# A streamed transformer trunk on eight cores: weight loads, modulation sums and attention steps in another order

**Profiler page.** How to read it: one execution, slowest core, us unless ns; L and a number is a source line. 1 busy time by engine, 2 the same in 40 slices (tenths; PEclk the granted TensorE clock), 3 DMA queues, 4 the chain that set the end, 5 groups by cost and what they waited for, 6 DMA issues and landing times. The chain is left out here.

```text
span 500.4 us, 7870 instructions; the slowest of 8 cores (490.9 to 500.4 us)
## 1 busy us (share of the span) xinstructions
PE 464.4 (93%) x3225; PEld 267.6 (53%) x3225; DVE 276.3 (55%) x589; ACT 156.5 (31%) x367; POOL 33.7 (7%) x21
## 2 busy tenths in 40 slices
PE   9999998799999479899999999999989989999993
PEld 3388864476768423333344445557764367777430
DVE  1499925887987355434656763228773416533503
ACT  5344332343522300323243340051215143333411
POOL 0000000000110000000000001005570000000100
PEclk9999999788888758788899999999999989999998
DMA  8999999999899997999999999999999999999500
GB/s 251 320 330 311 286 322 331 346 337 322 259 334 340 338 346 268 301 354 315 346 333 344 342 329 344 327 330 338 337 344 323 341 337 333 337 338 335 193 0 21
DMA packets 22809, 153.67 MB, mean 307 GB/s; under 512 B 2677, under 2 KB 3885, under 8 KB 4342
## 3 DMA queue, kind: packets, MB, share of 16 engines
q1 hardware_dynamic: 20896, 151.27, 90.0%
q10 hardware_dynamic: 1878, 1.91, 1.7%
HBM read 152.89 MB, written 0.27 MB: 306 GB/s over the span
## 5 line engine op out<-in xcount | busy, mean ns | idle before, releaser
L1265 DVE CUSTOM_DVE_ANT_0 ada_buf<-ada_buf,cact,prm 128x1024 f32<-128x1024 f32 x96 | 119.2, 1279 | 28.0 <-DMA ada_buf<-ada_w 28.0
L950 PE MATMUL psum<-raw,h_f 128*98 128x512 f32 x208 | 100.0, 636 | 0.4 <-ACT h_f L622 0.3
L1470 DVE SCALAR_TENSOR_TENSOR taps<-psum,prm,taps 128x96 f32<-128x96 f32 (+1 forms) x176 | 38.7, 292 | 65.1 <-ACT taps L780 65.1
L950 PEld LDWEIGHTS psum<-raw,h_f 128*98 128x98 f32 x208 | 35.6, 176 | 54.2 <-issue 53.5
L1110 PE MATMUL psum<-raw,h_f 128*64 128x256 f32 x480 | 56.0, 386 | 0.0
L1110 PEld LDWEIGHTS psum<-raw,h_f 128*64 128x64 f32 x480 | 33.5, 138 | 18.4 <-issue 3.5
L780 ACT ACTIVATE taps<-psum,prm 128x96 f32<-128x96 f32 (+1 forms) x88 | 29.6, 416 | 31.2 <-PE psum L1083 15.8
L488 POOL TENSOR_TENSOR diag<-ident,mod 128x512 f32<-128x512 f32 x8 | 11.0, 1378 | 396.3 <-PE psum L885 156.5
L1101 PE MATMUL psum<-raw,h_f 128*32 128x128 f32 x960 | 30.2, 279 | 0.4 <-ACT h_f L622 0.4
L869 PE MATMUL psum<-w_hi,hk_hi 128*128 128x512 f32 x64 | 30.4, 475 | 0.0
L1101 PEld LDWEIGHTS psum<-raw,h_f 128*32 128x32 f32 x960 | 25.7, 111 | 6.3 <-issue 5.9
(11 more groups left out here) (149 smaller groups left out, 564.6 us busy)
## 6 DMA issues: line engine op xcount, KB each, us to landing
raw<-w_halves SPq DMA_DIRECT2D x94, 1024.0 KB, 20.7
ada_buf<-ada_w SPq DMA_DIRECT2D x48, 1024.0 KB, 15.7
xt<-x_win SPq DMA_DIRECT2D x2, 1024.0 KB, 7.5
bias<-rel_scratch ACTq DMA_DIRECT2D x2, 294.0 KB
x<-x_loc ACTq DMA_DIRECT2D x1, 392.0 KB
prm<-params ACTq DMA_DIRECT2D x1, 320.5 KB, 10.0
out<-xn SPq DMA_DIRECT2D x2, 128.0 KB, 2.3
maskt<-key_mask ACTq DMA_DIRECT2D x1, 196.0 KB
```

The lines of the kernel that those rows point to most:

```text
L950: last = M(psum[0:t, bank], h_f[:, k, 0:t], raw_half(h)[:, cols], start=(k == 0), stop=(k == DK - 1))
L1265: op = V.tensor_tensor_reduce(place[:, j], place[:, j], cact[:], 1.0, col("ada_b", mod_at(layer, part, m)), ALU.mult, ALU.add, mod_col(lay ...
L1470: op = V.scalar_tensor_tensor(out=tap, in0=psum[:, TR_AT[c % 2], t_in * j + back:t_in * j + back + t], scalar=col("ff", w), in1=tap, op0=A ...
```

**Timings so far.**

- device time, three runs: 497.86, 499.74, 499.85 us
- the profiled execution: 502.23 us
- its span, slowest core (core 2): 500.4 us, clock 0.919
- spans of cores 0 to 7: 490.9, 494.2, 500.4, 496.9, 490.9, 496.6, 496.1, 498.9 us
- TensorE busy (core 2): 464.4 us, 93%
- VectorE busy: 276.3 us, 55%
- ScalarE busy: 156.5 us, 31%
- DMA: 153.67 MB, mean 307 GB/s

**Reference program.**

```python
for layer in range(2):
    mod = silu(c) @ ada_w[layer] + ada_b[layer]          # 6 vectors of 1024
    sh1, sc1, g1, sh2, sc2, g2 = split(mod, 6)
    h = rmsnorm(x, norm_g[layer, 0]) * (1 + sc1) + sh1
    y = diff_attention(h) if layer == 0 else conformer_conv(h)
    x = x + g1 * y
    h = rmsnorm(x, norm_g[layer, 1]) * (1 + sc2) + sh2
    x = x + g2 * conv_ffn(h)                             # 1024 -> 2 x 2816 -> 1024
return rmsnorm(x, final_g)

# diff_attention: q, k, v = split(h @ w_in); 8 heads, two softmax maps per head (64 wide),
#   p = softmax(q0 k0) - lam * softmax(q1 k1); o = rmsnorm(p @ v) * (1 - 0.2); o @ w_out
# conformer_conv: GLU(h @ w_pw1), causal depthwise conv of 31 taps, layernorm, silu, @ w_pw2
# conv_ffn: h @ w_up, causal depthwise conv of 3 taps, silu(g) * val, @ w_down
```

**Modification.** SyncE's list of loads, the places of the sums in VectorE's list, the order of steps on ScalarE and TensorE in the attention, and some warming matmuls. Nothing is computed in another way.

The loads: v's halves and the later weight halves come earlier, the units later.

```diff
             load_half("q", 0, 1)
+            load_after("v", 0, 0, ("k", 0, 0))
+            load_half("q", 1, 0)
             load_units(8)
-            load_half("q", 1, 0)
-            load_units(9)
-            load_after("v", 0, 0, ("k", 0, 0))
             load_half("q", 1, 1)
-            load_units(10)
             load_after("v", 0, 1, ("k", 0, 1))
-            load_units(11, 12, 13)
+            load_units(9, 10, 11, 12)
...
             for n in (5, 6):
                 for half in range(2):
                     sp.wait_ge(o_mm, HEADS)
                     load_half("up0", n, half)
-                load_units(n + 28)
+                load_units(n + 23)
             load_after("up0", 7, 0, ("o", 0, 0))
             load_after("up0", 7, 1, ("o", 1, 0))
-            load_units(35)
             load_after("up0", 8, 0, ("o", 0, 1))
             load_after("up0", 8, 1, ("o", 1, 1))
-            load_units(36)
             for n in range(ATT_CHUNKS + SLOTS, len(CHUNKS)):
...
                     load_half(*CHUNKS[n], half)
-                if n <= ATT_CHUNKS + SLOTS + 6:
-                    load_units(37 + n - ATT_CHUNKS - SLOTS)
-                if CHUNKS[n][0] == "up1" and CHUNKS[n][1] < 3:
-                    load_units(44 + CHUNKS[n][1])
+                if n <= ATT_CHUNKS + SLOTS + 13:
+                    load_units(30 + n - ATT_CHUNKS - SLOTS)
+                if CHUNKS[n][0] == "up1" and CHUNKS[n][1] < 4 and CHUNKS[n][1]:
+                    load_units(43 + CHUNKS[n][1])
```

VectorE's order, from the end of the attention to the conformer:

```diff
             mix(7)
             gain_of(1)
+            summed(21)
+            summed(22)
+            o_norm(0)
+            o_turned(0)
             summed(23)
+            o_norm(1)
+            o_turned(1)
             summed(24)
             summed(25)
-            summed(26)
-            o_norm(0)
-            o_turned(0)
-            summed(27)
-            o_norm(1)
-            o_turned(1)
-            summed(28)
-            summed(29)
...
             residual(0, LOCAL, [END_OF["o", c] for c in range(2)])
             norm(1)
-            summed(30)
-            up_dve(0, LOCAL, {c: [(summed, 31 + c)] for c in range(UPS)})
+            summed(26)
+            up_dve(0, LOCAL, {c: [(summed, 27 + c)] for c in range(UPS)})
             gain_of(2)
+            summed(38)
+            summed(39)
+            gain_of(3)
+            summed(40)
+            summed(41)
+            residual(1, T_CONV, [END_OF["dn0", DOWNS - 1]] * 2)
+            norm(2)
             summed(42)
             summed(43)
-            gain_of(3)
-            residual(1, T_CONV, [END_OF["dn0", DOWNS - 1]] * 2)
-            norm(2)
```

```diff
+        Q_AT = (TR_AT[0], MOD_AT)
...
-            keep_clock(3, 2)
+            keep_clock(1, 2)
             for m in range(4):
                 tile_squares(m)
-            keep_clock(1, 2)
...
             queries(0)
             queries(1, [(turn_q, 0)])
-            v_half(0, 0, [[(logits, 0), (turn_q, 1)], [(logits, 1)], [(turn_p, 0)], [(logits, 2)]])
-            v_half(0, 1, [[(turn_p, 1)], [(logits, 3)], [(turn_p, 2)], [(logits, 4)]])
-            v_half(1, 0, [[(turn_p, 3)], [(logits, 5)], [(gate_0, 0), (turn_p, 4)], [(logits, 6)]])
-            v_half(1, 1, [[(turn_p, 5), (gate_0, 1)], [(logits, 7)], [(turn_p, 6)],
-                          [(attend, 0), (attend, 1), (attend, 2), (attend, 3)]])
-            turn_p(7)
+            logits(0)
+            v_half(0, 0, [[(turn_q, 1), (logits, 1)], [(turn_p, 0)], [(logits, 2)], [(turn_p, 1)]])
+            v_half(0, 1, [[(logits, 3)], [(turn_p, 2)], [(logits, 4)], [(turn_p, 3)]])
+            v_half(1, 0, [[(logits, 5)], [(gate_0, 0), (turn_p, 4)], [(logits, 6)], [(turn_p, 5)]])
+            v_half(1, 1, [[(gate_0, 1), (logits, 7)], [(turn_p, 6)], [(turn_p, 7), (attend, 0), (attend, 1)],
+                          [(attend, 2), (attend, 3)]])
...
                     if c:
                         turn(c - 1)
+                    if c in beside and kind == "p1":
+                        sum_taps(beside[c])
...
-            ups("p1", 4, T_CONV, "p1", READY[2], {2: 0})
+            ups("p1", 4, T_CONV, "p1", READY[2], {3: 0})
             sum_taps(1)
...
-            keep_clock(4, RES_AT[0])
+            keep_clock(2, RES_AT[0])
             tile_sum(0, sum_mm)
-            keep_clock(3, RES_AT[0])
+            keep_clock(2, RES_AT[0])
```

More of the change, by code:

```diff
@@ L400, in _ @@
             load_half("q", 0, 1)
+            load_after("v", 0, 0, ("k", 0, 0))
+            load_half("q", 1, 0)
             load_units(8)
-            load_half("q", 1, 0)
-            load_units(9)
-            load_after("v", 0, 0, ("k", 0, 0))
             load_half("q", 1, 1)
-            load_units(10)
             load_after("v", 0, 1, ("k", 0, 1))
-            load_units(11, 12, 13)
+            load_units(9, 10, 11, 12)
             load_after("v", 1, 0, ("k", 1, 0))
-            load_units(14, 15)
+            load_units(13)
+            load_after("o", 0, 0, ("q", 0, 0))
+            load_units(14)
+            load_after("o", 1, 0, ("q", 0, 1))
+            load_units(15)
             load_after("v", 1, 1, ("k", 1, 1))
             load_units(16)
-            load_after("o", 0, 0, ("q", 0, 0))
+            load_after("o", 0, 1, ("q", 1, 0))
             load_units(17)
-            load_after("o", 1, 0, ("q", 0, 1))
-            load_units(18)
+            load_after("o", 1, 1, ("q", 1, 1))
             load_after("up0", 0, 0, ("v", 0, 0))
-            load_units(19)
-            load_after("o", 0, 1, ("q", 1, 0))
+            load_units(18, 19)
+            load_after("up0", 0, 1, ("v", 0, 1))
             load_units(20)
[L421 to L424, removed]
             load_after("up0", 2, 0, ("v", 1, 0))
-            load_units(24)
+            load_units(21, 22)
             sp.wait_ge(logit_mm, 2 * HEADS)
             load_half("up0", 1, 0)
+            load_units(23)
+            load_half("up0", 1, 1)
+            load_units(24)
+            load_after("up0", 2, 1, ("v", 1, 1))
             load_units(25)
[L430 to L433, removed]
             load_after("up0", 3, 0, ("v", 1, 1))
-            load_units(29)
+            load_units(26)
             load_half("up0", 3, 1)
-            load_units(30)
-            load_units(31)
             load_half("up0", 4, 0)
+            load_units(27)
             load_half("up0", 4, 1)
-            load_units(32)
             for n in (5, 6):
@@ L519, in load_table, with hi_pieces @@
                 A.activation(sm(TABLE), ones[:, 0:1], function).then_inc(act_step, own.tick())
+            def hi_pieces(h, pieces):
+                act.wait_ge(*half_ready(h))
+                for piece in pieces:
+                    cols = piece_of(piece)
+                    A.activation(hi_of(h)[:, cols], raw_half(h)[:, cols], ACT.Copy).then_inc(hi_done, 1)
             def hi(h):
@@ L525, in hi @@
                     act.wait_ge(half_used, SPLIT[NUMBER[h] - HI_BUFS] + 1)
[L526 to L532, removed]
+                A.activation(hi_of(h)[:], raw_half(h), ACT.Copy).then_inc(hi_done, 4 if h < 4 else 1)
             def inverse_rms(dst, src, ln, eps, n, k, t, done):
@@ L559, in _ @@
             A.activation(rstd[:], rstd[:], ACT.Exp, scale=-0.5).then_inc(rstd_ready, 1)
-            hi(HALF["k", 0, 0])
+            hi_pieces(HALF["k", 0, 0], (0, 1))
             def tile_high(m):
@@ L591, in tile_of @@
                 tile_local(m)
-            tile_of(0)
+            tile_high(0)
+            hi_pieces(HALF["k", 0, 0], (2, 3))
+            tile_local(0)
             act.wait_ge(rel_mm, 1)
@@ L634, in q_evacuate @@
                 act.wait_ge(half_used, END_OF["q", c])
-                A.activation(xn[0:LOCAL, S * c:S * (c + 1)], psum[0:LOCAL, TR_AT[c]], ACT.Copy, scale=HD ** -0.5)\
+                A.activation(xn[0:LOCAL, S * c:S * (c + 1)], psum[0:LOCAL, Q_AT[c]], ACT.Copy, scale=HD ** -0.5)\
                  .then_inc(q_evac, 1)
@@ L686, in _ @@
             q_of(0)
+            hi(HALF["v", 0, 1])
             q_evacuate(1)
-            hi(HALF["v", 0, 1])
             exp_of(0)
@@ L694, in _ @@
             pt_evacuate(1)
+            exp_of(3)
             hi(HALF["v", 1, 0])
             pt_evacuate(2)
-            exp_of(3)
+            exp_of(4)
+            pt_evacuate(3)
             v_evacuate(0)
@@ L701, in _ @@
             v_evacuate(3)
-            exp_of(4)
-            pt_evacuate(3)
+            exp_of(5)
             hi(HALF["v", 1, 1])
-            exp_of(5)
             pt_evacuate(4)
@@ L708, in _ @@
             exp_of(6)
+            pt_evacuate(5)
             gate_evacuate(0, 1)
-            pt_evacuate(5)
             exp_of(7)
             pt_evacuate(6)
+            v_evacuate(4)
+            v_evacuate(5)
             pt_evacuate(7)
-            for n in range(4, 8):
-                v_evacuate(n)
+            v_evacuate(6)
+            v_evacuate(7)
             def o_statistics(g):
@@ L914, in _ @@
```

(57 more changed lines are left out.)

**After the run.** The kernel now needs 3.2% more time.

The changed kernel takes 514.58 us (513.52 to 516.22, four runs) against 499.14 us before (497.86 to 499.85, four runs): ratio 1.0315, 95% interval 1.0278 to 1.0352, slower.

A forecast was written before the change was run, and what follows sets the result against it. The DMA stream was taken as the bound: the residual waits for unit 41 until about 334 us. Then 334 + 175 to the end + 2 gave 511 us, less 1 for the slower profiled execution: 510 us, between 502 and 515.

The forecast's parts named there:

- count of transfers: Unit 41's landing ahead of the first down projection's residual: 7 transfers more, 22 us behind 310 to 314 us, so 332 to 336.
- gaps that were to be recovered: In the DMA stream ahead of unit 41's landing: 2 to 4 us of recovered gaps taken off.
- deduction of 1 us from span to measured time: At the end of the sum: 1 us less than 511 us for the slower profiled execution.
- From the residual to the end: From the first down projection's residual at 334 us to the kernel's end: 175 us, plus 2 us.
- a TensorE at a lower clock: Behind the residual's wait: a cold TensorE costs 1 us.
- fewer warming matmuls: Ahead of the layer norm, near the end: the shorter warming run gives back about 1 us.
- upstream gain: From the start to the first up projection: some 10 us gained, with no effect on the residual at about 334 us.
- wait for the heads' normalisation: In the attention: TensorE's wait of 7.4 us, no longer behind four sums, counted in the gain of some 10 us.
- Two smaller terms: Upstream: about 3 us from fewer warming matmuls before the first statistics; part of a 3.1 us wait at the second head's logits.
- second wait behind the first: At the conformer's first gating product: units 42 and 43 land about 351 us, just behind it, costing some 2 us.
- strongest way to the other side: At the residual: unit 41 in time, the attention's 10 us stay, 490 us; chance of faster 0.08.

**Why the prediction was right, and which of its terms were off.**

The forecast was 510 us, within 502 to 515, slower with a chance of 0.88; measured were 514.58 us, inside the range and near its upper end. It rested on one step. The modulation weights come in units of 1 MB, which VectorE sums in a fixed order. The units moved back in the one stream of loads, and the sum of unit 41 stands in VectorE's list ahead of the residual behind the first down projection; so this residual starts when that unit has landed, whatever ran ahead. That is what happened. The unit was summed at 334.59 us on the slowest core, behind a wait of 6.7 us for its landing, and the residual followed at 337.01 us, against 324.5 and 316.3 us on two cores of the kernel before.

**Main cause, as the runs show it.** It is the late place of the units' loads together with the place of their sums in VectorE's order. With only the late units put into the kernel before, it took 518.2 us (ratio 1.0398), as slow as the whole change. With the units put back in time in the changed kernel, the ratio was 0.9967. With the loads left late and only the sums taken out of the way, the residual ahead of them and four of the six spread over the conformer's steps, the six cores at a granted clock of 0.96 to 0.97 took 488.9 to 493.1 us instead of 510.7 to 514.4, no more than the 490.9 to 500.4 us of before. (The measured median of that kernel, 507.48 us, is set by cores at a clock of 0.92.) So on those cores the late loads by themselves cost nothing that shows; what costs is an in-order engine that asks for them before it does work whose data is there.

**The count of transfers was right, and the landing partly by luck.** Seven transfers of 3.1 us behind unit 43, the last that stood ahead of the residual before, gave 332 to 336 us for the landing of unit 41; it was summed at 334.59 us on core 5 and 331.71 us on core 2. From core to core the shift was not the same: unit 41 was summed 17.3 to 23.6 us later than unit 43 before, where seven transfers make 21.7 us. The late cores of before were shifted less and the early ones more. The DMA page of the Trainium skill ("DMA: Bandwidth & Descriptors", Anatomy of one DMA — SWDGE (gpsimd) path) says that semaphore waits happen on the sequencer that issues a DMA and that the DMA engines only consume their queues. The trace agrees: SyncE issued loads at 318.7, 328.0 and 337.1 us on core 5, each time when a sum had ended, and from 310 to 340 us the DMA share stayed at 1.00.

**The gaps that were to be recovered were mis-sized.** The forecast took 2 to 4 us off every core for gaps in the stream that earlier issue would fill. Against the 21.7 us of seven transfers, 4.2 us came back on core 2, which had gaps (mean DMA share 0.97 between 60 and 160 us, 0.99 after), and its residual started at 334.13 us; 0.9 us came back on core 5, and on core 4, which had none (share 1.00), unit 41 came 1.9 us later than the count says. The time is that of the slowest core, and that one started the residual at 337.0 us, not 334: 3 us of the miss. The deduction of 1 us from span to measured time did not come either (514.4 and 514.58 us).

**From the residual to the end two terms were off and cancelled.** 177 us had been forecast and 177.4 (514.4 - 337.0) were measured on core 5, but that agreement is luck. The forecast added 2 us because unit 43's sum also stands ahead of the conformer's gating product, and 1 us for a TensorE at a lower clock after its wait. Measured from the residual to the first gating product were 18.4 to 20.2 us on the eight cores against 15.0 to 15.4 before, in the mean 4.1 us more. Behind TensorE's wait of 29.7 us the granted clock was 0.50 (1.2 GHz), and eight transposes took 1.54 us; in the kernel with all sums behind the residual it was 1.00 (2.4 GHz) there, and they took 0.88 us. From the gating product to the end, where 1 us was to be gained by fewer warming matmuls, it took 156.0 to 157.7 us against 159.2 to 160.9, in the mean 3.2 us less. What those 3.2 us are owed to was not taken apart.

**The upstream gain was too small in the forecast, and did not matter.** About 10 us until the up projection were forecast. Core 2 began it at 181.94 us instead of 204.70 us, core 4 at 182.34 us instead of 199.91 us. The wait for the heads' normalisation had been read on the core with the lowest clock, where it was 7.4 us. On core 4 it was 14.1 us: it ended when a unit had landed and been summed, near 176 us on both cores, and a faster TensorE only waited longer for it. (The normalisation stands behind two sums now, in place of four, not behind none.) Two smaller terms missed the other way. With four warming matmuls fewer ahead of them and two fewer between them, the first statistics began at 9.8 instead of 11.6 us but took 9.5 us instead of 7.8, so that what follows them began at 19.3 instead of 19.4 us; the k products began 1 us earlier, not 3. And the wait for the second head's logits grew from 3.1 to 6.6 us, its end moving 2.3 us. Little of it reached the end: with an attention that was 18 us slower the kernel took 0.8% more behind the late units.

**The second wait behind the first was seen but priced only in the first one's shadow.** With all sums moved behind the residual, the residual started at 309.7 us on the core shown and the gating product still at 357.3 us, and the kernel took 517.0 us. In the changed kernel the two waits lie one in the shadow of the other.

**The strongest way to the other side** was that unit 41 would be in time and the attention's 10 us kept, 490 us. Unit 41 was not in time. Nor would the 10 us have been kept: with the units put back in time the kernel stayed at 0.9967 of before. TensorE of one core then waited 6.8 and 3.2 us for down weights. The stream was the next limit, so no more than a few us of the attention's gain could have shown.

**What to carry to other kernels.**

Where one queue feeds everything and stays full, count transfers: a tile's place in the queue times the time of one transfer gives its landing time, here within 5 us for a shift of seven places, and an engine that runs faster does not bring it forward. Whoever moves loads back must look at each in-order engine that waits for them and ask what stands behind that wait; the sum must be placed behind its landing, not only ahead of its use. And taking away one such wait shows nothing while a later tile of the same stream stands a few instructions further on (517.0 us against 514.58 here): look for the next one before moving the first.

**What the runs showed of the hardware.**

With four of the units' sums spread over the conformer, halves of VectorE's sums, 1.28 us when alone, took 1.97 to 3.23 us beside GpSimd's products of 128 x 1023 elements, while reductions beside the same products kept to 1.22 us. The Trainium skill says ("SBUF — State Buffer", Who interferes with whom) that a VectorE instruction with two SBUF inputs contends with a GpSimd instruction that reads SBUF, and one with a single such input does not; the trace agrees for both kinds, the sum reading a unit and the conditioning row, the reduction one tile. The stretch was not an extra price of the spreading: in the changed kernel VectorE's own products of the convolution stood beside GpSimd's, and some took 1.86 to 3.18 us in place of 1.22. From the first gating product to the layer norm's first reduction it took 44.0 us with the sums spread (core 0) and 34.0 us in the changed kernel (core 5), 10 us for four sums that take 9.7 us when alone.
